# Moving an overlaid scratch region behind the constant tables, and reordering the expert tiles inside it

### What is the reference?

```python
def swiglu(h, w1, w3, w2):
    return (jax.nn.silu(h @ w1) * (h @ w3)) @ w2

def moe_swiglu(h, router_w, w1, w3, w2):
    logits = (h @ router_w).astype(jnp.float32)
    top_val, top_idx = lax.top_k(logits, TOP_K)
    gates = jax.nn.softmax(top_val, axis=-1)
    dense_gate = jnp.sum(jax.nn.one_hot(top_idx, N_EXPERTS, dtype=jnp.float32) * gates[..., None], axis=-2).astype(h.dtype)
    out = jnp.zeros_like(h)
    for e in range(N_EXPERTS):
        out = out + dense_gate[..., e:e + 1] * swiglu(h, w1[e], w3[e], w2[e])
    return out
```

### Which lines change?

The allocations are put in another order. The constant tables and small vectors (`constants` to `small`) now come before the overlay instead of behind the expert tiles. In the overlay, `MP` and `MPT` now come first, then `XEH`/`XEL` and `GTH`/`GTL`; `YEH`/`YEL` stay last. The scratch views `OV[...]` keep their offsets in the overlay. Nothing else is changed.

```diff
@@ -194,14 +194,6 @@
         HH = sb("h_high", [P, KT, TOK], F32R)
         HL = sb("h_low", [P, KT, TOK], F32R)
         Y = sb("y", [P, KT, TOK])
-        OVS = ExitStack()
-        OV = OVS.enter_context(nc.sbuf_tensor("overlay", [P, 12288], F32))
-        OVS.close()
-        XEH, XEL = sb("xe_high", [P, KT, 2, CAP], F32R), sb("xe_low", [P, KT, 2, CAP], F32R)
-        GTH, GTL = sb("gt_high", [P, 2, 512], F32R), sb("gt_low", [P, 2, 512], F32R)
-        MP = sb("expert_onehot", [P, 2, NE, CAP], F32R)
-        MPT = sb("expert_onehot_t", [P, NE, SEQ], F32R)
-        YEH, YEL = sb("ye_high", [P, D], F32R), sb("ye_low", [P, D], F32R)
         CON = sb("constants", [P, C_ALL])
         TAB = sb("angles", [P, 4, SEQ])
         IDR = sb("ident_r", [P, P], F32R)
@@ -212,6 +204,14 @@
         MOD = sb("modulation", [P, 2, 48, 2])
         VEC = sb("affine", [P, 2, 4, KT, 2])
         SM = sb("small", [P, 64])
+        OVS = ExitStack()
+        OV = OVS.enter_context(nc.sbuf_tensor("overlay", [P, 12288], F32))
+        OVS.close()
+        MP = sb("expert_onehot", [P, 2, NE, CAP], F32R)
+        MPT = sb("expert_onehot_t", [P, NE, SEQ], F32R)
+        XEH, XEL = sb("xe_high", [P, KT, 2, CAP], F32R), sb("xe_low", [P, KT, 2, CAP], F32R)
+        GTH, GTL = sb("gt_high", [P, 2, 512], F32R), sb("gt_low", [P, 2, 512], F32R)
+        YEH, YEL = sb("ye_high", [P, D], F32R), sb("ye_low", [P, D], F32R)
         PS = [ctx.enter_context(nc.psum_tensor(f"bank{i}", [P, 512], F32)) for i in range(8)]
```

### Where does the old version spend its time?

The page is one execution under the profiler, slowest core; times in us unless marked ns, Lnnn a source line. Parts: engine busy times, 40 slices in busy tenths (PEclk is TensorE's granted clock), DMA queues, the critical chain, the costliest instruction groups (busy, mean ns, idle before and its releaser), DMA issues.

```text
span 1953.1 us, 23260 instructions
## 1 busy us (share of the span) xinstructions
PE 1858.0 (95%) x9604; PEld 1497.9 (77%) x9604; DVE 1269.4 (65%) x1197; ACT 1078.0 (55%) x1102; POOL 27.3 (1%) x42
## 2 busy tenths in 40 slices
PE   5998898999989989898799999999999999999998
PEld 4876476888878868647688888888888888888886
DVE  4334625322223263264688988989889898898987
ACT  4323535222222254244577777777777777777775
POOL 0000000000000000130000000000000000000000
PEclk9999899999999989999799999999999999999999
DMA  9653163623222362331499999999999999999994
GB/s 314 194 162 121 46 192 109 215 86 108 87 87 91 104 207 68 97 109 54 173 344 371 354 381 349 365 373 361 376 342 366 377 359 374 341 369 374 359 372 175
DMA packets 264225, 473.89 MB, mean 243 GB/s; under 512 B 17144, under 2 KB 116400, under 8 KB 264112
## 3 DMA queue, kind: packets, MB, share of 16 engines
q1 hardware_dynamic: 263760, 471.41, 68.2%
q0 software_dynamic: 352, 0.92, 0.3%
HBM read 471.25 MB, written 1.05 MB: 242 GB/s over the span
## 4 chain that ended last, share of the span: by engine, by line
PE 90%; DVE 3%; ACT 2%; DMA 2%; SPq 1%; issue 1%; POOL 0%; DVEq 0%; ACTq 0%
PE bank L528 26%; PE bank L530 26%; PE bank L529 26%; PE bank L595 2%; PE bank L791 2%; PE bank L765 2%; PE bank L2015 1%; PE bank L1977 1%; PE bank L780 1%; SPq L973 1%; PE bank L603 1%; PE bank L385 1%; DVE small L843 1%; DMA raw_weights<-in_ev_w_in 1%; ACT split_high L507 1%
## 5 line engine op out<-in xcount | busy, mean ns | idle before, releaser
L1532 DVE TENSOR_TENSOR split_low<-raw_weights,split_high 128x2048 fp32r<-128x2048 f32 x224 | 513.0, 2290 | 45.2 <-ACT split_high L1295 42.7
L1295 ACT ACTIVATE split_high<-raw_weights 128x2048 fp32r<-128x2048 f32 x222 | 426.1, 1919 | 140.1 <-PE bank L530 140.1
L528 PE MATMUL bank<-h_high,split_high 128*128 128x512 f32 (+1 forms) x848 | 325.9, 384 | 16.7 <-DVE split_low L512 5.9
L512 DVE TENSOR_TENSOR split_low<-raw_weights,split_high 128x1024 fp32r<-128x1024 f32 x118 | 143.7, 1225 | 301.8 <-ACT split_high L507 301.7
L529 PE MATMUL bank<-h_low,split_high 128*128 128x512 f32 (+1 forms) x848 | 322.6, 380 | 0.0
L530 PE MATMUL bank<-h_high,split_low 128*128 128x512 f32 (+1 forms) x848 | 322.0, 380 | 0.0
L1532 DVE TENSOR_TENSOR h_low<-raw_weights,h_high 128x2048 fp32r<-128x2048 f32 x112 | 256.7, 2292 | 54.7 <-ACT h_high L1295 53.7
L528 PE MATMUL bank<-split_high,xe_high 128*128 128x512 f32 x672 | 266.5, 397 | 0.0
L530 PE MATMUL bank<-split_high,xe_low 128*128 128x512 f32 x672 | 262.3, 390 | 0.0
L529 PE MATMUL bank<-split_low,xe_high 128*128 128x512 f32 x672 | 261.8, 390 | 0.0
L1295 ACT ACTIVATE h_high<-raw_weights 128x2048 fp32r<-128x2048 f32 x112 | 214.9, 1919 | 49.7 <-PE bank L530 49.7
(11 more groups left out here) (256 smaller groups left out, 2461.1 us busy)
## 6 DMA issues: line engine op xcount, KB each, us to landing
raw_weights<-in_moe_w SPq DMA_DIRECT2D x336, 1024.0 KB, 6.7
raw_weights<-in_w_mod SPq DMA_DIRECT2D x48, 1024.0 KB, 7.4
raw_weights<-in_ffn_w SPq DMA_DIRECT2D x33, 1024.0 KB, 5.3
raw_weights<-in_ev_w_in SPq DMA_DIRECT2D x10, 1024.0 KB, 9.1
raw_weights<-in_od_w_in SPq DMA_DIRECT2D x8, 1024.0 KB, 6.9
raw_weights<-in_ev_w_out SPq DMA_DIRECT2D x4, 1024.0 KB, 9.1
raw_weights<-in_od_w_out SPq DMA_DIRECT2D x4, 1024.0 KB, 9.1
overlay<-in_rpb SPq DMA_DIRECT2D x32, 64.0 KB, 2.3
```

Of the source, the lines that this page charges most:

```text
L512: dve.tensor_tensor(half_of(s, j, SPL[:, s % NSPLIT, :]), half_of(s, j, raw_of(split_at[s])), half_of(s, j, SPH[:, s % NSPLIT, :]).bitcast ...
L528: pe.matmul(ps, wh, xh, start=first, stop=False)
L1295: act.activation(esplit(u)[0], RAW[:, u % NRAW, :], ACT.Copy).then_inc(S("e_high"), 1)
L1532: dve.tensor_tensor(lo, RAW[:, u % NRAW, :], hi.bitcast(F32), ALU.subtract).then_inc(S("e_low"), 1)
```

### What were the times without the change?

| | |
|---|---|
| median of 3 runs | 1952.9 us |
| lowest, highest | 1950.06, 1955.03 us |
| the profiled execution | 1955.03 us, span 1953.1 us |
| mean granted TensorE clock | 0.972 |
| PE busy | 1858.0 us (95%) |
| PEld busy | 1497.9 us (77%) |
| DVE busy | 1269.4 us (65%) |
| ACT busy | 1078.0 us (55%) |
| DMA | 473.89 MB, mean 243 GB/s |

### Did it help?

The edit cost 1.3% of the run time.

The change made the kernel slower: 1978.69 us median (1975.27 to 1979.45, 4 runs) against 1952.05 us of the kernel before in the same comparison, a ratio of 1.013 with a 95% interval of 1.0116 to 1.0144, or 26.6 us between the medians. The two profiled spans, 1953.1 and 1978.6 us, are 25.5 us apart. The instructions of every engine are the same, in the same order, and so are the bytes that are moved.

The account below looks back on a forecast made before the run. The prediction took TensorE's own pace to bound the kernel from 980 us on. With removed 0 and added 0, 1952.9 us was to stay, between 1946 and 1960 us, with 0.82 for within 0.3%.

Parts of the forecast that it names:

- every term of the sum: Whole kernel: no instruction, wait or byte is removed, tiles only move; removed 0, added 0, so 1952.9 us stays.
- The argument for it: Expert stage: xe and gt matmuls, reading different places, both take 391 to 397 ns, so nothing points to slower fetching.
- The other side: Stretch 980 to 1930 us: operands fetched 2 ns slower in over 4,000 matmuls, some 8 us added, 1961 us; chance 0.10.
- TensorE's own pace: From 980 us on: TensorE is busy all the time at granted clock 1.00 and bounds the kernel.
- The stated pace of 218 ns: Windows between 1000 and 1800 us: with 906 to 921 matmuls in each, one 512-column matmul starts about every 218 ns.

### Why the prediction of no difference was wrong

**The main cause.** The small tables that now stand ahead of the overlay (the scratch region in whose bytes the expert tiles lie) take 15,488 bytes in a partition, which isn't a multiple of 256. So xe and gt, the weight operands of all expert products, came to lie 128 bytes off the streamed operands (the split expert weights) modulo 256, and each 512-column matmul of such a pair starts about 6 ns later (233.2 instead of 227.3 ns on average). There are 4,032 of them, 4,032 x 5.9 ns = 24 us. From the first of them to the end of the trace it took 23.4 us longer (1004.5 instead of 981.1 us). The rest of the 26.6 us between the medians was not traced to the change: the stretch ahead of the experts varies by up to 6 us between traces, with the change or without it. With 384 unused bytes that restore the distance the changed kernel took 1953.14 us, ratio 1.0002 (0.9993 to 1.0012) to the kernel before; with 128 unused bytes ahead of the overlay the old order took 1977.25 us, ratio 1.0128; with the same 128 bytes ahead of every tile it took 1951.43 us, ratio 0.999.

**The step that failed** was the claim that every term of the sum is zero because no instruction, wait or byte is changed. It put the cost of new addresses at nothing and so took a matmul's pace as independent of where its operands lie. It depends on that: the changed kernel has the same matmuls in the same order, but they start 233.2 ns apart instead of 227.3, and most groups of them take 395 ns from start to modelled end instead of 389 or 390.

**The argument for it was empty.** The prediction said that the rows did not point to a cost of places, since xe and gt matmuls, which read different places, both took 391 to 397 ns. But in the kernel before xe, gt and all streamed tiles lie at 128 modulo 256: only one distance was in those rows, zero. The sizes of the moved tables would have given the other one. They add up to 15,464 bytes, and to 15,488 with the 24 bytes that the allocator leaves behind the 3,464 bytes of constants: 60 times 256 and 128 more.

**The other side was right in kind and its size wrong.** The prediction named it as operands that are fetched more slowly on a TensorE without slack, with a guess of 2 ns for each of over 4,000 matmuls, 1961 us, and gave 0.10 to slower by over 0.3%. That the matmuls are slower at the new places and that TensorE has no slack holds, and so does the count; whether it is the fetching isn't shown, and the price was 6 ns. The range, 1946 to 1960 us, left even that guess outside, and no row stood behind the 2 ns.

**What was right:** that TensorE's own pace sets the end from 980 us on. This is why 6 ns of a matmul reached the end nearly undiminished, 23.4 of 24 us: ScalarE and VectorE only waited longer (ScalarE for matmul L530 124.7 us instead of 116.8 between 1000 and 1800 us). The stated pace of 218 ns was not that of a 512-column matmul, as the 906 to 921 matmuls of a window contain shorter ones; by start times it is 227 ns.

**Where the Trainium skill stands.** The page "SBUF — State Buffer", section "Who interferes with whom", gives TensorE two independent read ports, one for the streamed operand and one for weight loads, and says "PE and ACT never wait on anyone". No other engine was needed for the loss here, so the runs don't speak against the second half. The first half is harder to square with them: with two reads that had nothing to do with each other the distance between their places should not count, but a matmul took 227 ns with equal places and 233 ns with places 64 or 128 bytes apart. The measurement decides, though it doesn't show that the ports are where the time is lost. The page "TensorE: Matmul & The Clock Gate", section "Back-to-back issue gap", says that the spacing of matmuls is set by the weight load and the matmul together; the traces agree so far as they show it: the spacing changed when only the place of the weights did, with a weight load of 188 ns (median) in all of them that overlaps the stream.

**What stays open:** which part of the hardware loses the 6 ns. Shown are the dependence on the distance of the two operands, and that it belongs to the pair. Distances of 0, 64, 128 and 256 bytes were tried, no others: 64 bytes in a single run, 256 bytes in a single run and for the gt matmuls of the kernel with xe alone shifted by 128 bytes. That 256 is the period is read from these four. Whether the weights of the next matmul or its own streamed columns are held up can't be read from the records, whose matmul ends are modelled.

### What carries over to other kernels?

Where 512-column float32r matmuls stand back to back, give the weight tiles and the streamed tiles the same address modulo 256 bytes; here a pad of 384 unused bytes behind small tables of odd sizes was enough. Other widths and types would have to be measured. A diff that only reorders allocations is to be priced by the addresses that it makes: add up the sizes ahead of each matmul operand, with what the allocator rounds up. To see such a loss, compare the number of matmuls in equal windows, and the start times, since TensorE's busy share stays at 100% either way.

### What did the runs show of the hardware that was not expected?

- A 512-column float32r matmul with a weight load for each: 227 ns from start to start with operands 0 or 256 bytes apart modulo 512, 233.2 ns on average at 128 bytes (229 and 237 or 238 alternating in the changed kernel) and 233.3 ns at 64 bytes (231, 233, 236).
- After another kind of matmul the spacing needs a few matmuls to settle. In the changed kernel up to three of the eight matmuls that scatter an expert's results were still at 230 to 233 ns before 227 was reached. In the kernel before, six or ten matmuls behind nearly every group of four transposes (L2015) were off 227 ns as well. With unequal places none of the first 40 behind such a group came to 227 ns.
- The 256-column matmuls that gather tokens (L1977) had a median of 120 ns from start to start in both kernels, although the change put their operands 128 bytes apart too. Only streams of 512 columns were seen to pay; why is open.
